# Expert pairs of a routed layer: the down products placed behind the next pair's gate and up, the places turned as zeros and ones by rounded-format products, the slot weights by two small products

**Profiler page.** The page is one execution under the profiler, slowest core; times in us unless marked ns, Lnnn a source line. Parts: engine busy times, 40 slices in busy tenths (PEclk is TensorE's granted clock), DMA queues, the critical chain, the costliest instruction groups (busy, mean ns, idle before and its releaser), DMA issues.

```text
span 894.4 us, 14134 instructions
## 1 busy us (share of the span) xinstructions
PE 872.8 (98%) x5422; PEld 601.3 (67%) x5422; DVE 385.0 (43%) x752; ACT 318.2 (36%) x594; POOL 52.3 (6%) x31
## 2 busy tenths in 40 slices
PE   9999998999999999999999999999999999999995
PEld 8999997999999999765545445454544444444442
DVE  5798987357454555662222122122212221222124
ACT  4755554365555444342212212121212121212122
POOL 2454400000000000100000000000000000000001
PEclk9999999999999999999999999999999999999998
DMA  9866271095649765467899999999999999999981
GB/s 270 228 168 173 68 174 22 1 274 153 185 143 362 225 184 162 163 261 309 358 408 402 392 377 389 420 421 422 422 422 422 422 422 422 422 422 422 421 333 50
DMA packets 134707, 261.92 MB, mean 293 GB/s; under 512 B 14240, under 2 KB 107136, under 8 KB 110080
## 3 DMA queue, kind: packets, MB, share of 16 engines
q1 hardware_dynamic: 132480, 261.08, 79.1%
q10 hardware_dynamic: 2176, 0.13, 0.2%
HBM read 259.74 MB, written 1.44 MB: 292 GB/s over the span
## 4 chain that ended last, share of the span: by engine, by line
PE 87%; DVE 7%; ACT 2%; issue 2%; DMA 1%; SPq 0%; ACTq 0%; DVEq 0%
PE bank L527 25%; PE bank L895 25%; PE bank L938 13%; PE bank L866 7%; PE bank L874 7%; DVE wlo L1379 1%; PE bank L816 1%; PE bank L911 1%; PE bank L721 1%; PE bank L714 1%; PE bank L916 1%; ACT whi L1018 1%; PE bank L858 1%; PE bank L602 1%; DMA x_nat<-in_x 1%
## 5 line engine op out<-in xcount | busy, mean ns | idle before, releaser
L895 PE MATMUL bank<-ring,xg 128*64 128x512 f32 x1024 | 225.2, 592 | 0.0
L895 PEld LDWEIGHTS bank<-ring,xg 128*64 128x64 f32 x1024 | 73.5, 137 | 145.7 <-issue 145.6
L527 PE MATMUL bank<-xhi,whi 128*128 128x256 f32 x576 | 167.8, 291 | 0.7 <-DVE wlo L1379 0.5
L527 PE MATMUL bank<-xhi,wlo 128*128 128x256 f32 x576 | 162.9, 283 | 0.0
L527 PE MATMUL bank<-xlo,whi 128*128 128x256 f32 x576 | 162.8, 283 | 0.0
L1018 ACT ACTIVATE whi<-mixw 128x1024 fp32r<-128x1024 f32 x96 | 101.3, 1057 | 60.7 <-PE bank L527 55.4
L1379 DVE TENSOR_TENSOR wlo<-mixw,whi 128x1024 fp32r<-128x1024 f32 x79 | 102.5, 1303 | 41.6 <-ACT whi L1018 41.4
L938 PE MATMUL bank<-ring,hidT 128*64 128x512 f32 x512 | 116.9, 598 | 0.0
L527 PEld LDWEIGHTS bank<-xhi,whi 128*128 128x128 f32 x576 | 110.2, 191 | 1.8 <-issue 1.1
L527 PEld LDWEIGHTS bank<-xlo,whi 128*128 128x128 f32 x576 | 110.4, 192 | 0.4 <-issue 0.2
L527 PEld LDWEIGHTS bank<-xhi,wlo 128*128 128x128 f32 x576 | 110.2, 191 | 0.0
(11 more groups left out here) (283 smaller groups left out, 918.5 us busy)
## 6 DMA issues: line engine op xcount, KB each, us to landing
ring<-in_w_gate_e SPq DMA_DIRECT2D x64, 1024.0 KB, 9.1
ring<-in_w_up_e SPq DMA_DIRECT2D x64, 1024.0 KB, 11.5
ring<-in_w_down_e SPq DMA_DIRECT2D x64, 1024.0 KB, 10.0
mixw<-in_w_in SPq DMA_DIRECT2D x72, 512.0 KB, 5.1
mixw<-in_w_branch_b SPq DMA_DIRECT2D x8, 512.0 KB, 3.9
mixw<-in_w_branch_a SPq DMA_DIRECT2D x8, 512.0 KB, 3.8
mixw<-in_w_out SPq DMA_DIRECT2D x8, 512.0 KB, 4.3
x_nat<-in_x SPq DMA_DIRECT2D x2, 512.0 KB, 4.9
```

The costliest lines, as they stand in the source:

```text
L527: last = mm(dst, left[l], right[r], start=start and n == 0, stop=stop and n == 2, skip_group_check=True)
L895: last = mm(bank[0][64 * a:64 * a + 64, :], tokens[:, k, 64 * a:64 * a + 64], ring[:, slot + 3 * a:slot + 3 * a + 2, k * FE:(k + 1) * FE], ...
```

**Timings so far.**

| what | value |
|---|---|
| median of 3 runs | 896.11 us (895.84 to 897.29) |
| the profiled execution: time, span | 896.2 us, 894.4 us |
| TensorE products busy | 872.8 us (98%) |
| VectorE busy | 385.0 us (43%) |
| ScalarE busy | 318.2 us (36%) |
| chain that ended last, by engine | PE 87%; DVE 7%; ACT 2%; issue 2%; DMA 1% |
| chain by line, experts only | L895 25%, L938 13%, L866 7%, L874 7%, L911 1%, L916 1% |
| granted TensorE clock, mean | 0.994 |
| moved by DMA | 261.92 MB |

**Task.**

```python
def swiglu(x, w_gate, w_up, w_down):
    return (jax.nn.silu(x @ w_gate) * (x @ w_up)) @ w_down

def expert_block(acc, inp):
    tok, wt, e = inp                      # a block of up to 128 tokens of expert e
    xb = x_ext[tok]
    yb = swiglu(xb, w_gate_e[e], w_up_e[e], w_down_e[e]) * wt[:, None].astype(xb.dtype)
    return acc.at[tok].add(yb), None
```

**Patch.** The order of the work on TensorE in one pair's step becomes: gate and up of this pair, down products of the previous pair, half of the gathers, the places turned, half of the scatter of the previous pair, the other gathers, the other half of the scatter, the hidden values turned. The places (zeros and ones, tile `pick`, now double-buffered) are turned by products with an identity in the rounded format, not as weighed places (`wpick`) by exact turns; they land in the bank that held gate and up. The weights per slot (`wslot`) come from two products of four columns with the experts' weights, split into a rounded part and the rest (`whl`, `wnow`), and are added up from four columns, where a sum over 256 columns stood before. ScalarE and VectorE write the results of the previous pair behind this pair's gate. `gather` takes the buffer of the places as an argument; the first steps, the last steps and the passes that run only where an expert has more than 64 tokens are adapted. The core of the diff:

```diff
-    pick = at("pick", [P, TT, BATCH * SLOTS], TEMP, F32R)
-    wpick = at("wpick", [P, 2, TT, BATCH * SLOTS], place["pick"])
-    drop = at("drop", [P, 2, T], place["wpick"], F32R)
+    pick = at("pick", [P, 2, TT, BATCH * SLOTS], TEMP, F32R)
+    ident_r = at("ident_r", [P, P], place["pick"], F32R)
+    whl = at("whl", [P, TT, 2, NE], place["ident_r"], F32R)
+    wnow = at("wnow", [P, 2, TT, 2, BATCH], place["whl"], F32R)
+    drop = at("drop", [P, 2, T], TEMP + 6144, F32R)
+    assert place["wnow"] <= TEMP + 6144
...
-        def stream(first_pair, i):
-
-            for b in range(2):
-                j = first_pair + i * 2 + b
-                sp.wait_ge(gu_done, j)
-                sp.sem_inc(load_turn, 1)
-                load_expert(i * 2 + b, b, (0, 1, 3, 4))
-                sp.wait_ge(down_done, j * 2 - 2)
-                sp.sem_inc(load_turn, 1)
-                load_expert(i * 2 + b, b, (2, 5))
-
-        with sp.Fori(1, PAIRS // 2) as i:
-            stream(0, i)
+        def gate_up(base, pair, b):
+
+            sp.wait_ge(gu_done, base + pair)
+            sp.sem_inc(load_turn, 1)
+            load_expert(pair, b, (0, 1, 3, 4))
+
+        def down(base, pair, b):
+
+            sp.wait_ge(down_done, (base + pair) * 2 - 2)
+            sp.sem_inc(load_turn, 1)
+            load_expert(pair, b, (2, 5))
+
+        def stream(base, first):
+
+            gate_up(base, first, first % 2)
+            with sp.Fori(0, (PAIRS - 2 - first) // 2) as i:
+                for n in range(2):
+                    pair, b = i * 2 + (first + 1 + n), (first + 1 + n) % 2
+                    gate_up(base, pair, b)
+                    down(base, pair - 1, 1 - b)
+            gate_up(base, PAIRS - 1, 1)
+            down(base, PAIRS - 2, 0)
+            down(base, PAIRS - 1, 1)
+
+        stream(0, 2)
...
-        def scatter(b, part):
-
-            for n in part:
-                t, s, half = n // 4, n // 2 % 2, n % 2
-                last = mm(bank[4 + 2 * t + s][:], drop[:, b, t * P:(t + 1) * P], yr[:, half, s * 512:(s + 1) * 512],
-                          start=False, stop=False, skip_group_check=True)
-            return last
-
-        def pair_step(q, i, m, shared_too=False, gathers=True):
-
-            b, n = m % 2, i * 2 + m // 2
+        def turn_places(b, buffer):
+
+            own = [pick[:, buffer, t, b * P:(b + 1) * P] for t in range(TT)]
+            for t in range(TT):
+                mm(bank[0][:, t * P:(t + 1) * P], own[t], ident_r[:], start=True, stop=True)
+            for t in range(TT):
+                last = mm(bank[0][:, T:T + 4], own[t], wnow[:, buffer, t, :, 2 * b:2 * b + 2], start=(t == 0),
+                          stop=(t == TT - 1))
+            last.then_inc(wp_turned, 1)
+
+        def turn_hid():
+
+            for f in range(2):
+                last = tr(bank[1][:, f * P:(f + 1) * P], hid[:, f], ident)
+            last.then_inc(hid_turned, 1)
+
+        def scatter(b, s):
+
+            for n in range(4):
+                t, half = n // 2, n % 2
+                mm(bank[4 + 2 * t + s][:], drop[:, b, t * P:(t + 1) * P], yr[:, half, s * 512:(s + 1) * 512],
+                   start=False, stop=False, skip_group_check=True)
+
+        def down(b, j, loaded):
+
+            slot = 6 * b
+            pe.wait_ge(hidT_set, j + 1)
+            for a in range(2):
+                pe.wait_ge(exp_in[slot + 3 * a + 2], loaded)
+            for s in range(2):
+                for f in range(2):
+                    for a in range(2):
+                        last = mm(bank[1 + s][64 * a:64 * a + 64, :], hidT[:, f, 64 * a:64 * a + 64],
+                                  ring[:, slot + 3 * a + 2, f * D + s * 512:f * D + (s + 1) * 512],
+                                  start=(f == 0), stop=(f == 1))
+                last.then_inc(down_done, 1)
+
+        def pair_step(q, i, m, shared_too=False, last_four=False):
+
+            b, g, n = m % 2, m // 2, i * 2 + m // 2
             j = q * PAIRS + (i * 4 + m)
+            loaded = q * 256 + i * 32 + g * 16 + 16
             slot = 6 * b
+            gathers = not last_four or m < 2
+            first = not last_four and isinstance(i, int) and i == 0 and m == 0
+            opening = first and shared_too
             for a in range(2):
                 for w in range(2):
-                    pe.wait_ge(exp_in[slot + 3 * a + w], q * 256 + i * 32 + (m // 2) * 16 + 16)
-            opening = shared_too and i == 0 and m == 0
+                    pe.wait_ge(exp_in[slot + 3 * a + w], loaded)
             if not opening:
                 pe.wait_ge(xg_set, q * 64 + n * 4 + 4)
-            pe.wait_ge(hid_set, j + 1)
-            tokens = xg[m // 2][:, b]
+                pe.wait_ge(drop_set, j * 3)
+            tokens = xg[g][:, b]
             for k in range(KC):
                 if opening and k % 2 == 0:
                     pe.wait_ge(xg_set, k // 2 + 1)
@@ -896,29 +941,33 @@
                               ring[:, slot + 3 * a:slot + 3 * a + 2, k * FE:(k + 1) * FE],
                               start=(k == 0), stop=(k == KC - 1))
             last.then_inc(gu_done, 1)
+            if not first:
+                down(1 - b, j - 1, loaded if b == 1 else loaded - 16)
 
             if shared_too and i == 0 and 0 < m < 3:
                 pe.wait_ge(hsT_set, m)
             if gathers:
-                pe.wait_ge(pick_set, q * 64 + n * 4 + 6)
+                pe.wait_ge(pick_set, q * 32 + n * 2 + 4)
                 pe.wait_ge(xg_set, q * 64 + n * 4 + 4 + 2 * b)
-                gather(2 * b)
-            else:
-                pe.wait_ge(pick_set, q * 64 + n * 4 + 4)
-            pe.wait_ge(ylo_set, j * 2 + 2)
-            pe.wait_ge(drop_set, j * 2 + 2)
-            for t in range(TT):
-                last = tr(bank[2][:, t * P:(t + 1) * P], wpick[:, m // 2, t, b * P:(b + 1) * P], ident)
-            last.then_inc(wp_turned, 1)
-            scatter(1 - b, range(4))
-            pe.wait_ge(hid_set, j + 2)
-            for f in range(2):
-                last = tr(bank[1][:, f * P:(f + 1) * P], hid[:, f], ident)
-            last.then_inc(hid_turned, 1)
+                gather(2 * b, 1 - g)
+            pe.wait_ge(hid_set, j + 1)
+            pe.wait_ge(wnow_set, q * 16 + n + 1)
+            turn_places(b, g)
+            ending = last_four and m == 3
+            if not first:
+                pe.wait_ge(drop_set, j * 3)
+                pe.wait_ge(ylo_set, j * 2 - 1)
+                if ending:
+                    turn_hid()
+                scatter(1 - b, 0)
             if gathers:
                 pe.wait_ge(xg_set, q * 64 + n * 4 + (5 + 2 * b))
-                gather(2 * b + 1)
-            scatter(1 - b, range(4, 8)).then_inc(scat_done, 1)
+                gather(2 * b + 1, 1 - g)
+            if not first:
+                pe.wait_ge(ylo_set, j * 2)
+                scatter(1 - b, 1)
+            if not ending:
+                turn_hid()
             if shared_too and i == 0:
 
                 pe.wait_ge(shared_in[1], 16)
@@ -928,22 +977,32 @@
             elif shared_too and i == 1:
                 pe.wait_ge(shared_in[2], 16)
                 shared_down(m // 2, m % 2)
-            pe.wait_ge(drop_set, j * 2 + 4)
-            pe.wait_ge(hidT_set, j + 2)
-            for a in range(2):
-                pe.wait_ge(exp_in[slot + 3 * a + 2], q * 256 + i * 32 + (m // 2) * 16 + 16)
-            for s in range(2):
-                for f in range(2):
-                    for a in range(2):
-                        last = mm(bank[1 + s][64 * a:64 * a + 64, :], hidT[:, f, 64 * a:64 * a + 64],
-                                  ring[:, slot + 3 * a + 2, f * D + s * 512:f * D + (s + 1) * 512],
-                                  start=(f == 0), stop=(f == 1))
-                last.then_inc(down_done, 1)
+
+        def last_pair(q, done):
+            j = q * PAIRS + (PAIRS - 1)
+            down(1, j, q * 256 + 256)
+
+            def part(t, s, half):
+
+                return mm(bank[4 + 2 * t + s][:], drop[:, 1, t * P:(t + 1) * P], yr[:, half, s * 512:(s + 1) * 512],
+                          start=False, stop=False, skip_group_check=True)
+
+            pe.wait_ge(drop_set, j * 3 + 3)
+            pe.wait_ge(ylo_set, j * 2 + 1)
+            for t in range(TT):
+                part(t, 0, 0)
+                part(t, 0, 1).then_inc(done, 1)
+            pe.wait_ge(yhi_set, j * 2 + 2)
+            for t in range(TT):
+                part(t, 1, 0)
+            pe.wait_ge(ylo_set, j * 2 + 2)
+            for t in range(TT):
+                part(t, 1, 1).then_inc(done, 1)
 
...
-        def pair_step(q, i, m, gathers=True):
-            b, n = m % 2, i * 2 + m // 2
-            j = q * PAIRS + (i * 4 + m)
-            act.wait_ge(gu_done, j + 2)
-            act.wait_ge(hid_set, j + 1)
-            A(gact[:], bank[0][:, 0:FE], ACT.Silu).then_inc(act_set, 1)
-            if gathers:
-                evacuate(q, n + 1, 2 * b, 1 - m // 2)
```

(187 more changed lines are left out.)

9 lines of the change are left out of this document (removed).

**Estimate beforehand.** The prediction took TensorE to bound the expert stage. An estimated 0.25 us more per pair over 32 pairs gave 8 us on top of the kernel before, so 904 us, range 897 to 911.

**Outcome.** Slower: a run takes 0.88% more time than it did.

The changed kernel takes 904.18 us (median, 903.41 to 904.27) against 895.98 us before (895.37 to 897.29), a ratio of 1.0088 with a 95% interval of 1.007 to 1.0105: slower by 8.2 us. The prediction said 904.

What follows compares the result with a forecast made beforehand.

Steps and rivals of the forecast that it cites:

- TensorE's own work bounds the stage: Expert stage: no TensorE row in a 14.86 us pair waits for another engine, so moving down products removes no wait.
- The places' slot: Per pair on TensorE: two exact turns (0.14 us) give way to four rounded products, 0.30 to 0.52 us more.
- The mechanism: Per pair on TensorE: two 128-column and two four-column products, each with its own weight load, replace two exact turns.
- The term: Expert stage: 0.25 us more per pair, estimated, after part of 0.30 to 0.52 us hides behind neighbours.
- the deduction for hiding: Turning and joining around the gathers: part of the added 0.30 to 0.52 us hides behind neighbours, leaving 0.25 us.
- The lower price: Four new products per pair: if the weight load sets the pace, 0.11 us each, 0.44 us together.
- 32 pairs give 8 us: Expert stage: 0.25 us more in each of 32 pairs adds 8 us to the kernel.
- the first term: Expert stage: the added TensorE work of the new places and slot weights, 8 us over 32 pairs.
- The old exact turns might cost drains: Around the places' turns: rounded products spare drains, a pair shrinks about 0.1 us, kernel near 893 us; faster given 0.13.
- Down slots freed later bring no wait: Weight ring: slots are needed later by as much; a late transfer making TensorE wait was given little chance.
- Nothing waited for VectorE's weighing: Expert stage: VectorE loses the weighing of the places, but nothing waited for it, so no time is gained.

**Why the prediction was right, and where it missed.**

The changed kernel took 904.18 us where the kernel before took 895.98. The main cause is the pair of four-column products that now give the slot weights. They hold TensorE, which was busy for all of 100 us in the middle of the expert stage, for about 0.2 us in each of 32 pairs. With them alone taken out, the kernel went from 904.18 to 897.96 us and the period, the time from one pair to the next, from 15.06 to 14.84 us. The smaller cause is a longer end of the kernel, by 2.31 us.

- *TensorE's own work bounds the stage, and moving the down products removes no wait.* Right. With the order changed alone, the stage took 485.58 us where it had taken 485.73. The price of turning the hidden values right ahead of gate and up (0.31 us for 0.14) was not foreseen; a shorter second gather and scatter cancelled it (0.95 and 0.92 us for 1.03 and 1.03).
- *The places' slot, the time in which TensorE turns the places and makes the slot weights, grows by 0.30 to 0.52 us per pair; part hides behind neighbours, and 0.25 us lasts.* The mechanism was right. The term was a little large: the slot grew from 0.14 to 0.36 us, and over the 28 pairs from the third on the period grew by 0.208 us in the mean (428.65 for 422.82 us). So almost nothing of the 0.22 us hid; the deduction for hiding stood in for a price that was too high. The lower price, the same time for each product whatever its columns, was the one that held, at 0.09 us and not 0.11: the two products of 128 columns started 0.09 us apart on average, and so did those of four. The two wide ones alone filled 0.18 us. That the load of the stationary operand sets this pace fits, but no run changed the load by itself. The Trainium skill says in "TensorE: Matmul & The Clock Gate", LDWEIGHTS (loading the stationary operand), that a load's time follows the columns of the stationary operand, which are 128 for all four products here. For 128 columns the formula of the Trainium skill gives an estimate of 107 ns; these slots show 0.09 us for a load and its product, and the measurement decides.
- *32 pairs give 8 us.* The step that missed: the sum had one term, and the time came from two. The stage gave 6.31 us. The rest came from a stretch that the prediction did not look at, the jump over unused code ahead of the last norm, where VectorE stands 2.3 us longer and ScalarE 2.0 us. With that code and its jump taken out the changed kernel took 901.13 us, and neither engine stood there. With the new order alone the 2.3 us were there, and with the new places alone they were not. That the total was met within 0.2 us is partly luck: the first term was 1.7 us too large and the second was missing. The Trainium skill has a mechanism for such a stand in "Runtime: NRT & Kernel Launch", Instruction fetch mechanics: a taken branch to code outside what has been fetched waits until that is fetched. The trace agrees so far as 2.83 us pass behind VectorE's branch while four packets, 0.04 MB, arrive on the instruction queues; with the new places alone 0.15 us pass behind it and none arrives. The kernel before stands there for about 0.5 us. What makes the stand long in the new order is open. Longer skipped code is not enough: with four more steps of it written out in the kernel before, that kernel took 895.61 us, no change.
- *The old exact turns might cost drains that the rounded products spare, for a faster kernel (given 0.13).* It did not happen: with the small products gone and rounded turns kept, the period was 14.84 us against 14.83 to 14.85 us with exact turns in the same order.
- *Down slots freed later bring no wait.* Right: the median landing of a down block went from 10.0 to 14.5 us behind its issue, and TensorE still never waited for the weights.
- *Nothing waited for VectorE's weighing.* Right: VectorE's busy time fell by 14.2 us, and the stage became no shorter by it.

**What to carry to other kernels.**

Where TensorE has no gap, count its instructions: here a product of four columns cost as much as one of 128, 0.09 us, so sums or weights that an engine with room can make should stay there. Look beyond the loop that a change touches, at the code behind it: a branch over code that never runs cost 0.15 to about 0.5 us on the path to the end in three of these kernels and 2.8 to 3.2 us in three others, and an edit elsewhere made the difference. Two errors of opposite sign can meet the right total; the periods, the stage and the end have to be checked one by one.

**What was not expected of the hardware.**

- The time between starts in the places' slot did not depend on the number of columns: 0.09 us for 128 as for four.
- The same pair of exact turns held TensorE for 0.14 us ahead of a gather and for 0.31 us ahead of the gate and up products in plain float32 on half the columns. The gather of the same eight products took 0.95 us behind a scatter and 1.03 us behind exact turns.
- The branch over unused code cost VectorE 2.83 us in the changed kernel, 2.85 us with the new order alone, 3.15 us without the small products, about 0.5 us in the kernel before and 0.15 us with the new places alone. When the skipped code of the kernel before was made longer, the end of the kernel did not move (2.33 and 2.34 us).
